# Beginning sixteen sample-state loads from GpSimd's queue instead of SyncE's in a hybrid decoder layer

**Profile.** One profiled execution on the slowest core, in us unless ns is written; L12 is line 12 of the kernel. 1 busy time (PEld: TensorE's weight loads), 2 busy tenths in 40 slices (PEclk: granted clock), 3 DMA queues, 4 the chain that ended last, 5 costly groups with the idle time before them and its releaser, 6 DMA issues.

```text
span 2825.8 us, 56764 instructions; the slowest of 8 cores (2799.2 to 2825.8 us)
## 1 busy us (share of the span) xinstructions
PE 2587.6 (92%) x18839; PEld 1731.3 (61%) x18963; DVE 1485.2 (53%) x3262; ACT 904.9 (32%) x2477; POOL 330.1 (12%) x278
## 2 busy tenths in 40 slices
PE   4789989989989999999688899999999999999997
PEld 3567777868777767777656645544544455444543
DVE  5666766666766667868564524244224432443145
ACT  5836446455555454544321202100000000000004
POOL 3001001000101002101122100100111011101102
PEclk9989999989989999999877899999999999999998
DMA  9626244243442456654566874836763686457643
GB/s 220 144 63 85 51 78 68 58 67 71 78 74 54 65 55 62 58 70 59 133 181 190 200 156 86 121 37 75 90 74 36 71 90 75 41 66 90 75 46 134
DMA packets 517414, 250.41 MB, mean 89 GB/s; under 512 B 364649, under 2 KB 488453, under 8 KB 513418
## 3 DMA queue, kind: packets, MB, share of 16 engines
q0 software_dynamic: 307152, 105.00, 34.5%
q1 hardware_dynamic: 209838, 140.73, 20.1%
q10 hardware_dynamic: 144, 1.05, 0.1%
HBM read 302.02 MB, written 49.71 MB: 124 GB/s over the span
## 4 chain that ended last, share of the span: by engine, by line
PE 80%; DVE 7%; issue 4%; DMA 4%; ACT 3%; POOL 1%; SPq 1%; DVEq 0%; ACTq 0%; POOLq 0%
PE pb L1351 13%; PE pb L1788 12%; PE pb L1792 12%; PE pb L1801 12%; PE pb L1767 4%; PE pb L1385 4%; PE pb L1303 4%; PE pb L1293 3%; PE pb L1287 3%; DVE tmb L2342 2%; DMA w<-w_in 1%; PE pb L1656 1%; PE pb L1518 1%; PE pb L1512 1%; PE pb L1506 1%
## 5 line engine op out<-in xcount | busy, mean ns | idle before, releaser
L1351 PE MATMUL pb<-hT,w 128*128 128x348 bf16 (+1 forms) x2976 | 517.9, 319 | 32.3 <-DVE Q L2345 12.3
L1351 PEld LDWEIGHTS pb<-hT,w 128*128 128x128 bf16 x2976 | 292.1, 100 | 171.0 <-issue 37.2
L2342 DVE TENSOR_TENSOR fft<-sil,pb 128x512 bf16<-128x512 f32 x132 | 73.2, 555 | 606.2 <-PE pb L1792 606.2
L1792 PE MATMUL pb<-h2t,wu 128*128 128x512 bf16 (+1 forms) x2069 | 362.5, 325 | 2.3
L1788 PE MATMUL pb<-h2t,wg 128*128 128x512 bf16 (+1 forms) x2077 | 360.9, 325 | 1.8
L2316 ACT ACTIVATE sil<-pb 128x512 f32<-128x512 f32 x132 | 64.8, 491 | 928.9 <-PE pb L1788 928.9
L1801 PE MATMUL pb<-wd,fft 128*128 128x512 bf16 x1551 | 342.3, 379 | 2.4 <-DVE x L2342 0.7
L2342 DVE TENSOR_TENSOR x<-x,pb 128x512 f32<-128x512 f32 x396 | 269.5, 687 | 70.3 <-PE pb L1801 69.8
L1788 PEld LDWEIGHTS pb<-h2t,wg 128*128 128x128 bf16 x2112 | 179.4, 98 | 168.3
L1792 PEld LDWEIGHTS pb<-h2t,wu 128*128 128x128 bf16 x2112 | 178.9, 98 | 166.1
L1801 PEld LDWEIGHTS pb<-wd,fft 128*128 128x128 bf16 x1584 | 154.3, 98 | 185.5 <-issue 1.6
(11 more groups left out here) (388 smaller groups left out, 3832.8 us busy)
## 6 DMA issues: line engine op xcount, KB each, us to landing
w<-w_in POOLq DMA_DIRECT2D x52, 512.0 KB, 8.1
wg<-w_gate POOLq DMA_DIRECT2D x44, 512.0 KB, 7.1
wu<-w_up POOLq DMA_DIRECT2D x44, 512.0 KB, 9.3
wd<-w_down POOLq DMA_DIRECT2D x11, 2048.0 KB, 21.1
xs<-xin SPq DMA_DIRECT2D x17, 1024.0 KB, 7.2
xs<-xin SPq DMA_DIRECT2D x36, 256.0 KB, 2.9
y<-yb SPq DMA_DIRECT2D x9, 1024.0 KB, 4.2
gbc<-GRd SPq DMA_DIRECT2D x32, 256.0 KB, 3.8
```

The source lines that it names most:

```text
L1351: ins = pe.matmul(b[:, 0:n + 4], W3[:, kc, :], hT3[:, kc, t0:t0 + n + 4], start=(kc == 0), stop=(kc == 15))
L1792: ins = pe.matmul(b[:, 0:n], wu[:, kc, :], H2T3[:, kc, t0:t0 + n], start=(kc == 0), stop=(kc == 15))
L2342: done(dve.tensor_tensor(out, a, b, op), *what)
```

**Timings so far.**

- median of 3 runs: 2,836.64 us (2,831.74 to 2,837.98)
- profiled execution, span of its slowest core: 2,825.8 us (cores: 2,799.2 to 2,825.8)
- PE busy: 2,587.6 us, 92%
- DVE, ACT, GpSimd (POOL) busy: 53%, 32%, 12%
- GpSimd issue of one load w<-w_in or wg<-w_gate: 1,159 ns, 1,148 ns
- issue to landing, median, 1,395 to 1,660 us: st stores, hn stores, wo loads: 6.0, 13.5, 29.4 us
- DMA engines' time in that stretch: SyncE's queue q1, GpSimd's queue q0: 55.7%, 20.0%
- PE waited for a load of hn, in that stretch: 10.1 us, 2 times

**Task.**

```python
# gated DeltaNet, one chunk; S is the given state of a sample and head (128 x 128)
v_new = u_i - w_i @ S
o = qd_i @ S + qk_i @ v_new
S = S * gl_i + kd_i.T @ v_new
# SSD; h is the given state of a sample and head (64 x 128)
y_off = cd @ h
h = h * al + st
...
x = x + mix @ w_out
x = x + (silu(h2 @ w_gate) * (h2 @ w_up)) @ w_down
```

**Change tried.** The eight `stl` and the eight `hnl` loads are issued by GpSimd instead of SyncE. `stl(0)` waits for the end of the last unit's input projections instead of standing behind SyncE's `sin` loads; `hnl(0)` stands behind `stl(2)` in the plan. The other waits are the same. The plan is made anew with these nodes on GpSimd's list (`L`), at 1.2 us per issue instead of 0.9 and 0.7.

```diff
@@ plan_sample_gdn
     for h in range(8):
-        w = [(S, ('stl', h - 1))] if h else [(S, ('sin',))]
+        w = [(L, ('stl', h - 1))] if h else DEND
         if h >= 3:
             w.append(('dma', ('sts', h - 3), 1.0))
-        p.add(S, ('stl', h), 0.9, r, w)
-        p.add('dma', ('stl', h), 7.0, r, [(S, ('stl', h), 2.0)])
+        p.add(L, ('stl', h), 1.2, r, w)
+        p.add('dma', ('stl', h), 7.0, r, [(L, ('stl', h), 2.0)])
@@ plan_sample_ssm
     for b in range(8):
-        w = [(S, ('hnl', b - 1))] if b else DEND
+        w = [(L, ('hnl', b - 1))] if b else [(L, ('stl', 2))]
         if b == 1:
-            w.append((S, ('ssl',)))
+            w += send
         elif b == 2:
             w += [(P, ('sxt', 1)), (P, ('alp',))]
         elif b >= 3:
             w.append(('dma', ('hns', b - 3), 1.0))
-        p.add(S, ('hnl', b), 0.7, r, w)
-        p.add('dma', ('hnl', b), 7.0, r, [(S, ('hnl', b), 2.0)])
+        p.add(L, ('hnl', b), 1.2, r, w)
+        p.add('dma', ('hnl', b), 7.0, r, [(L, ('hnl', b), 2.0)])
@@ pool_prog
+        def stl(h):
+            if h == 0:
+                for k in (0, 1):
+                    pool.wait_ge(*C.at('ps', 'z', 13, k, 2))
+                    pool.wait_ge(*C.at('ps', 'fs', 13, k))
+            elif h >= 3:
+                pool.wait_ge(*C.at('gst_s', h - 3))
+            pool.dma_start(v3(ST[h % 3], 16), st_g[:, h].rearrange("s k v -> k s v")).then_inc(
+                C.inc('st%d' % (h % 3), 'st_in', h, by=16), 16)
+
+        def hnl(b):
+            if b == 0:
+                ...
+            elif b == 1:
+                pool.wait_ge(*C.at('ps', 'ym', 13, 15))
+                pool.wait_ge(*C.at('mix_outs', 13, 14))
+                pool.wait_ge(*C.at('mix_outs', 13, 15))
+                pool.wait_ge(*C.at('sst_p', 13))
+            elif b == 2:
+                pool.wait_ge(*C.at('ps', 'sxt', 1))
+                pool.wait_ge(*C.at('ps', 'alp'))
+            else:
+                pool.wait_ge(*C.at('sst_s', b - 3))
+            pool.dma_start(v3(HN[b % 3], 16), st_s[:, 2 * b:2 * b + 2].rearrange("s h p n -> (h p) s n")).then_inc(
+                C.inc('hn%d' % (b % 3), 'hn_in', b, by=16), 16)
@@ sp_prog
-        def stl(h):
-            ...
-        def hnl(b):
-            ...
```

More of the change, by code:

```diff
@@ L3107, in wo @@
                 C.inc('wo%d' % q4, 'wo', q4, by=16), 16)
-        steps = dict(w=w, wab=wab, dt=dt, me=me, sxz=sxz, sae=sae, bz=bz, wo=wo)
+        steps = dict(w=w, wab=wab, dt=dt, me=me, sxz=sxz, sae=sae, bz=bz, stl=stl, hnl=hnl, wo=wo)
         for name, *arg in ORDER['pool']:
@@ L3313, in sin @@
             dma(SZG, ZSd[:, 0:1024], 'szg', 'szg')
-        def stl(h):
-            if h >= 3:
-                sp.wait_ge(*C.at('gst_s', h - 3))
-            dma(v3(ST[h % 3], 16), st_g[:, h].rearrange("s k v -> k s v"), 'st%d' % (h % 3), 'st_in', h)
         def sts(h):
@@ L3418, in sp_prog @@
         steps = dict(rows=rows, small=small, zeros=zeros, norm=norm, hst=hst, ft=ft, grow=grow, spill=spill, gbc=gbc, nto=nto, ub=ub, rpo=rpo, rbl=rbl, pbl=pbl,
-                     gst=gst, mix=mix, gend=gend, gbs=gbs, hend=hend, ym=ym, sin=sin, stl=stl, sts=sts, snto=snto, sub=sub, spo=spo, spb=spb,
-                     smix=smix, sbcl=sbcl, ssl=ssl, hnl=hnl, hns=hns, symo=symo, x2=x2, mixg=mixg, mixs=mixs)
+                     gst=gst, mix=mix, gend=gend, gbs=gbs, hend=hend, ym=ym, sin=sin, sts=sts, snto=snto, sub=sub, spo=spo, spb=spb,
+                     smix=smix, sbcl=sbcl, ssl=ssl, hns=hns, symo=symo, x2=x2, mixg=mixg, mixs=mixs)
         for name, *arg in ORDER['sp']:
```

**Estimate beforehand.** The prediction took PE to bound the kernel nearly everywhere. It summed 3.3 + 5 - 3, about 5 to 6 us saved, to 2,831 us, range 2,814 to 2,845.

**After the run.** The kernel now needs 1.6% more time.

The changed kernel takes 2,879.1 us (median of 6) against 2,837.01 us (median of 6) before: 1.55% slower, ratio 1.0155 (1.0136 to 1.0174). The forecast was 2,831 us.

What follows compares the result with a forecast made beforehand.

Steps and rivals of the forecast that it cites:

- PE bounds the kernel nearly everywhere: Sample stage, about 1,358 to 1,632 us: 5 to 7 us of PE idle time per 20 us stretch winnable, nothing behind.
- The plan is also made anew, so the order of PE's steps can shift either way.: Whole kernel: replanning can shift the order of PE's steps either way; no size was given in the sum.
- The largest hole is the chain of a store of 26.42 us and a load of 6.22 behind it.: Sample stage: a state's store takes 26.42 us, then the load reusing its buffer 6.22 us; PE's largest hole.
- The store behind fewer bytes saves 3.3 us: SyncE's queue: hn load gone from ahead of the store, 6.6 us by queue order alone, half counted, 3.3 us.
- earlier loads save 5 us: Sample stage: earlier loads no longer stand behind stores in SyncE's order and come sooner; 5 us for all.
- A product that comes behind an issue on GpSimd costs 1.2 us, two or three times.: GpSimd's in-order queue: an sxz product behind a load issue loses 1.2 us, two or three times, 3 us back.
- Strongest way to slower: GpSimd: store wait delays sxz, last hn loads queue behind wo; about 6 us each, 2,846 us; slower by over 0.2%: 0.26.

Runs made afterwards that it cites:

- the longer search: Kernel before with the planner's search at 40 turns instead of 12, loads on SyncE: two counted executions, 2,820.53 and 2,833.95 us (median of all four 2,869.0).

**Why the prediction was wrong.**

The main cause of the loss is the plan, not the queue. The kernel's own scheduler is run anew when the nodes of the sixteen loads change, it found a plan that it estimates 20.9 us longer, and the list of every engine changed from early in the kernel on (PE's from step 94 of 2,222). In the first 1,300 us, before any moved load starts, PE was idle for 161.0 us in the mean of cores, where it had been for 141.5. With the new lists and the loads back on SyncE the kernel is 1.41% slower (ratio 1.0141); with the old lists and the loads on GpSimd it is 0.07% slower (1.0007, interval 0.999 to 1.0025), that is, the same. The change has both and is 1.55% slower.

Point by point:

- *PE bounds the kernel nearly everywhere, the loads move only inside the sample stage, and nothing behind it can be won.* The first part held, and for that very reason the conclusion failed: a reordered list costs wherever PE is the bound. Only the stretch behind the sample stage kept its time (from the first matmul of line 1767 to the last of line 1801 it is 1,175.6 us before and 1,174.9 after, means of cores). In the profiled executions the mean core was 25.4 us late at the last input-projection matmul, ahead of the first moved load, 32 us at the sequences' last SSD matmul (line 1581), 46 us at the output projection. The profiled execution of the kernel before was a short one (mean of cores 2,812.1 us, where ten others had 2,817.8), so up to 6 us of these differences may be its luck.
- *"The plan is also made anew, so the order of PE's steps can shift either way."* This is the step that failed. It was named and then entered the sum as zero, without a reason and with no width, though it was by far the largest term: +39.8 us in the mean of cores by the run that has it alone. Its sign could be known beforehand: the planner prints nothing, but it is plain arithmetic in the kernel, and its estimate of 1,631.7 against 1,610.9 us was to be had from the source.
- *The largest hole is the chain of a store of 26.42 us and a load of 6.22 behind it.* Of that chain PE waited 10.1 us for loads of hn on this core. Its longest wait from 1,340 to 1,660 us was another, 19.4 us for ACT near 1,360 us.
- *The store behind fewer bytes saves 3.3 us, earlier loads save 5 us.* With the loads moved and the old plan, the store and the load behind it took 29.8 us together in the mean of the eight cores (21.4 to 38.8), against 33.0 before (31.5 to 35.0). So the pair did shrink by 3.2 us, but the 3.3 us were half of 6.6 by a guess and from one core's chain, so that they met it is luck, and PE's waits for loads of hn fell by 2.0 us only. The 5 us for the other loads did not come: one wait went and another came, as shown below, and all waits of PE from 1,340 to 1,660 us make 61.7 us for 60.7 in the mean of cores. No gain was left: the mean of cores is 2.4 us higher, the slowest core the same.
- *A product that comes behind an issue on GpSimd costs 1.2 us, two or three times.* PE waited for sxz 4 times and 10.1 us with the old plan and the moved loads, against 3 times and 9.8 us before: in the mean of cores it is 10.0 us both times, so this term is nothing. GpSimd's issue did take the 1.15 to 1.20 us assumed, and where it waited for a store it held up no sxz product, only loads.
- *Strongest way to slower: a load that waits on GpSimd holds up sxz, and the last loads stand behind wo, two times 6 us, 2,846 us.* It did not happen. Twelve microseconds more are 2,848.6 us from the time before or 2,843 from the forecast, not 2,846, and the range ended at 2,845, below this rival. It had been drawn round the queue's terms alone and left the redrawn plan out.

Why the queue itself brings nothing is seen where the loads begin. Before, SyncE issued its reads of the sample inputs (skq, szg and others, 512 KB each) and then three st loads, in which it was held for 12.87 us. The stores sconv of the convolution's state stood behind them; ACT sat idle 18.56 us until one of these had freed its buffer, and PE waited 19.4 us for ACT. Core 4, SyncE's timeline:

```profile
1357.44 1.34 SPq L3147 DMA_DIRECT2D szg<-ZSd  x1
1359.00 12.87 SPq L3147 DMA_DIRECT2D st<-st_g  x3
```

ACT's timeline of it:

```profile
1379.75 0.26 ACT L1906 COPY cstb<-pb 51x128 f32<-51x128 f32 x1 [18.56 <-DMA sconv_p<-cstb]
```

With the loads on GpSimd and the old plan, GpSimd issues them in 3.59 us. But now they are in front: SyncE is held for 13.64 us in the read of szg that had taken 1.34, and PE waits 13.2 us for skq. The same core, SyncE's timeline (this kernel's lines are 13 further down):

```profile
1340.53 1.20 SPq L3188 DMA_DIRECT2D skq<-SCVd  x2
...
1344.82 13.64 SPq L3188 DMA_DIRECT2D szg<-ZSd  x1
```

GpSimd's timeline of it:

```profile
1340.34 3.59 POOL L3118 DMA_DIRECT2D st<-st_g  x3 [34.14 <-PE pb L1300]
```

And PE's longest waits from 1,340 to 1,420 us, before:

```profile
PE pb L1573 <- ACT em L2129: 19.4, 1, 19.4
```

and with the loads moved and the old plan:

```profile
PE pb L1300 <- DMA skq<-SCVd: 13.2, 1, 13.2
PE pb L1586 <- ACT em L2142: 6.6, 1, 6.6
```

One wait of 19.4 us became two of 19.8 together. In the mean of the eight cores the wait for ACT fell from 17.1 to 5.9 us and the wait for skq rose from 0.7 to 13.5. The load moved to another queue, the bytes did not move to other DMA engines: the profile counts both queues on the same 16, 54.6% of their time before and 54.9% with the loads moved (on the slowest core of each). The Trainium skill, page "Perfetto Trace Analysis", section "DMA Optimizations", says that it may make sense to give inputs to one DMA-capable engine and outputs to another; after the change this kernel has that for the sample states, which come in by GpSimd and go out by SyncE, and with the old plan it shows no gain from it (1.0007). The page "DMA: Bandwidth & Descriptors" of the Trainium skill, section "Queues, rings and completion order", says that a DMA engine alternates between the queues for which it has work; the two held-up issues above agree with shared engines, but no run here shows the alternation itself.

Still open is why the chip makes twice the planner's difference of the bad plan (+39.8 us for +20.9). The profiled executions split it in part. From the kernel before to the change PE's idle time over the whole span rose by 28 us in the mean of cores (226.8 to 255.1), and its busy time for the same matmuls by 17 us (2,585.3 to 2,602.6), at a mean granted clock of 0.942 instead of 0.950. The planner's assumed durations are fixed numbers without a clock, so at most the idle part is of the kind that it can see. No run separates the two. Also open is how far the slowest core gains from the longer search.

**What to carry to other kernels.**

Where a kernel computes its order with a heuristic search, a change to one node changes the whole program: first compare the lists of all engines and the planner's own estimate, then the diff. To measure such a change, keep the plan fixed and move only the nodes in question; in this kernel a difference of one or two per cent between two freely planned versions says nothing about the change (0.1 us of assumed duration, with nothing moved, gave 1.3%). And a term that is named as "can shift either way" belongs in the width of the range.

**What the runs showed of the hardware.**

An issue on SyncE's queue is not of fixed length. The same 512 KB read of szg held SyncE for 1.34 us on core 4 of the kernel before (1.3 to 3.6 us on its eight cores) and for 13.64 us (11.9 to 14.8) with 3 MB of loads on GpSimd's queue just begun and the old plan, while GpSimd's three issues of those loads took 3.59 us together. With the new plan it was 13.6 to 14.8 us with the loads on GpSimd and 1.3 to 2.5 us with them back on SyncE, so it goes with the loads and not with the plan. A busy GpSimd queue thus delays SyncE's issue too, though not the other way round as far as these traces show: GpSimd's issues of loads of st, hn and wo took 1.15 to 1.20 us each, also one beside stores on SyncE's queue, three issues in which SyncE was held for 27.47 us.
